# The place of the gate bias load in SyncE's order of issue

## What was changed

SyncE's load of the bias for the next block moves from the end of an odd iteration to a place ahead of the load of the raw rows and of the statistics' rows. Its wait (for the second add of the block) moves with it. The number of loads and their bytes stay as they were.

```diff
                     load_chunk(2)
                 if it % 2 == 0 and it // 2 + 1 < SLOTS + 1:
                     load_gk(it // 2 + 1)
+                if it % 2 and it // 2 + 1 < SLOTS:
+                    load_bias(it // 2 + 1)
                 if 1 <= it < FAR:
                     load_xr(it)
                 if it + 5 < TILES:
                     load_stats(it + 5)
-                if it % 2 and it // 2 + 1 < SLOTS:
-                    load_bias(it // 2 + 1)
             load_gk(SLOTS + 1)
```

## The program it belongs to

```
h = rms_norm(x, g_pre[l]) * (1.0 + scale) + shift
proj = h @ w_in[l]
...
la_f = (log_sigmoid(lr_f @ gk_up_fwd[l] + gk_bias_fwd[l]) / GLA_GATE_NORMALIZER)
la_b = (log_sigmoid(lr_b @ gk_up_bwd[l] + gk_bias_bwd[l]) / GLA_GATE_NORMALIZER)
o_f = gla_chunked(q, k, v, la_f, True)
o_b = flip(gla_chunked(flip(q), flip(k), flip(v), flip(la_b), False))
```

## Baseline

| | before |
|---|---|
| median of 3 runs | 590.48 us (588.66 to 601.77) |
| profiled execution | 592.0 us, span of its slowest core 590.4 us |
| spans of the 8 cores | 582.6 to 590.4 us |
| TensorE busy | 534.0 us (90%) |
| VectorE busy | 426.9 us (72%) |
| ScalarE busy | 326.7 us (55%) |
| chain that ended last | PE 68%; DVE 11%; issue 6%; ACT 6%; DMA 5% |

### Its profile

One profiled execution on the slowest core, in us unless ns is written; L12 is line 12 of the kernel. 1 busy time (PEld: TensorE's weight loads), 2 busy tenths in 40 slices (PEclk: granted clock), 3 DMA queues, 4 the chain that ended last, 5 costly groups with the idle time before them and its releaser, 6 DMA issues.

```text
span 590.4 us, 10434 instructions; the slowest of 8 cores (582.6 to 590.4 us)
## 1 busy us (share of the span) xinstructions
PE 534.0 (90%) x3364; PEld 468.9 (79%) x3364; DVE 426.9 (72%) x572; ACT 326.7 (55%) x504; POOL 225.4 (38%) x159
## 2 busy tenths in 40 slices
PE   2779887999999999977989889998999997999995
PEld 0337675878787878766689889998999997999995
DVE  0564657989898989768798986656555689759665
ACT  2224554858686868592666652345666544434352
POOL 1006002455463636465870742692000446724000
PEclk9786997999999999989999998999999998999998
DMA  7996343434342433362243323443433683695501
GB/s 221 332 344 198 102 140 109 140 113 142 108 144 107 143 108 113 113 230 72 71 137 130 129 72 122 165 154 133 143 97 118 215 286 131 235 336 226 209 7 72
DMA packets 19829, 91.03 MB, mean 154 GB/s; under 512 B 3248, under 2 KB 3248, under 8 KB 12992
## 3 DMA queue, kind: packets, MB, share of 16 engines
q1 hardware_dynamic: 18912, 85.12, 42.0%
q0 software_dynamic: 576, 4.19, 2.1%
q10 hardware_dynamic: 288, 1.05, 0.6%
HBM read 89.30 MB, written 1.05 MB: 153 GB/s over the span
## 4 chain that ended last, share of the span: by engine, by line
PE 68%; DVE 11%; issue 6%; ACT 6%; DMA 5%; SPq 1%; DVEq 1%; ACTq 0%
PE ps L693 11%; PE ps L695 10%; PE ps L694 10%; PE ps L672 4%; DMA ada_w<-ada 4%; PE ps L628 4%; PE ps L627 4%; PE ps L629 4%; PE ps L674 4%; PE ps L673 4%; DVE w_lo L1448 2%; PE ps L617 2%; PE ps L596 1%; DVE m_lo L1553 1%; PE ps L852 1%
## 5 line engine op out<-in xcount | busy, mean ns | idle before, releaser
L1448 DVE TENSOR_TENSOR w_lo<-stage,w_hi 128x1024 fp32r<-128x1024 f32 x82 | 130.8, 1620 | 43.5 <-ACT w_hi L1037 43.5
L1037 ACT ACTIVATE w_hi<-stage 128x1024 fp32r<-128x1024 f32 x82 | 85.3, 1056 | 101.8 <-PE ps L695 94.3
L693 PE MATMUL ps<-h_own_hi,w_hi 128*128 128x256 f32 (+1 forms) x384 | 110.8, 288 | 7.1 <-DVE w_lo L1448 6.3
L1895 POOL TENSOR_TENSOR m_sum<-m_sum,m_part 128x512 f32<-128x512 f32 x56 | 74.3, 1339 | 95.5 <-ACT m_part L1049 95.4
L695 PE MATMUL ps<-h_own_hi,w_lo 128*128 128x256 f32 (+1 forms) x384 | 109.0, 284 | 0.0
L694 PE MATMUL ps<-h_own_lo,w_hi 128*128 128x256 f32 (+1 forms) x384 | 109.0, 284 | 0.0
L693 PEld LDWEIGHTS ps<-h_own_hi,w_hi 128*128 128x128 f32 x384 | 73.1, 190 | 8.5 <-issue 8.4
L694 PEld LDWEIGHTS ps<-h_own_lo,w_hi 128*128 128x128 f32 x384 | 72.9, 190 | 0.3 <-issue 0.2
L695 PEld LDWEIGHTS ps<-h_own_hi,w_lo 128*128 128x128 f32 x384 | 73.1, 190 | 0.0
L672 PE MATMUL ps<-kw_hi,xn_hi 128*128 128x512 f32 x112 | 47.3, 423 | 11.5 <-ACT m_part L1049 5.3
L1049 ACT ACTIVATE m_part<-ps,scale_bwd 128x512 f32<-128x512 f32 x56 | 38.2, 682 | 29.4 <-DVE m_sum L1463 25.3
(11 more groups left out here) (262 smaller groups left out, 1408.7 us busy)
## 6 DMA issues: line engine op xcount, KB each, us to landing
stage<-chunks SPq DMA_DIRECT2D x41, 1024.0 KB, 5.5
xs<-xr SPq DMA_DIRECT2D x17, 512.0 KB, 4.9
ada_w<-ada SPq DMA_DIRECT2D x8, 1024.0 KB, 15.0
xt<-xt SPq DMA_DIRECT2D x16, 512.0 KB, 6.3
xr_s<-xr SPq DMA_DIRECT2D x13, 512.0 KB, 3.7
gate_w<-ada POOLq DMA_DIRECT2D x4, 1024.0 KB, 7.3
gk_in<-gk SPq DMA_DIRECT2D x9, 256.0 KB, 6.4
wk_in<-wk SPq DMA_DIRECT2D x4, 512.0 KB, 21.1
```

The source lines that it names most:

```text
L693: pe.matmul(bank, lhs[0], rhs[0], start=first, stop=False)
L1037: act.activation(w_hi[w_slot(n)][:, :, cols], stage[n % STAGES][:, :, cols], ACT.Copy).then_inc(chunk_hi, 1)
L1448: dve.tensor_tensor(w_lo[w_slot(n)][:, :, cols], stage[n % STAGES][:, :, cols], w_hi[w_slot(n)][:, :, cols].bitcast(F32), ALU.subtract).th ...
L1895: pool.tensor_tensor(m_sum[1][:, c, :], m_sum[1][:, c, :], m_part[n % 2][:, :], ALU.add).then_inc(m_bwd_added, 1)
```

## Timing with the edit

Run time went down by 0.59%.

The changed kernel is faster by 0.6%: its time over that of the kernel before is 0.9941, with a 95% interval of 0.9923 to 0.9959, so about 3.5 us of 590.48 us (0.0059 x 590.48), which makes 587.0 us. The profiled execution of the changed kernel took 586.16 us, with core spans of 579.1 to 584.6 us.

A forecast was written before the change was run, and what follows sets the result against it. It took VectorE's product of keys and decay to be bound by the last key matmul: 0.26 us gained, plus at most 0.3 us from ScalarE, so 0.3 to 0.6 us off 590.48 us; forecast 590.0 us, range 588.0 to 592.6 us.

The forecast's parts named there:

- the wait would vanish: First stage, second block's bias: load issued at about 72 us instead of 79.08 us, so VectorE's 4.19 us wait should vanish.
- what the wait was worth: VectorE's product of keys and decay, at 88.49 us, could start at 88.23 us at the earliest after the last key matmul: 0.26 us gained.
- the next step: Behind that product the rest of the chain, including TensorE's 4.11 us wait before 93.51 us, keeps its length.
- A low clock after an idle time of TensorE: Strongest slower case: bias transfer delays the next iteration's transposed tile, a second low-clock stretch costs 3 us, 593.5 us; no separate chance.
- the later blocks are worth little: Later odd iterations: VectorE waits for no bias on this core; loads behind go out under 0.5 us sooner, with nothing waiting.

## Looking back

### Why the prediction was wrong

It forecast 0.3 to 0.6 us of gain, 590.0 us with a range of 588.0 to 592.6 us; the kernel gained 3.5 us, and the 587.0 us that this makes lie below the range.

**Main cause.** In the first stage, SyncE issued the bias of the second block of tiles behind the raw rows, which had to wait for another buffer. The load left at 79.08 us and VectorE stood idle until 87.88 us for it (4.19 us on the slowest core, 1.71 to 4.19 us over the eight), and TensorE stood idle for the same time in front of its next products (4.11 us). With the load issued as soon as its buffer was free, at 72 us, the wait for the bias went on every core, and TensorE's idle time in front of those products fell from a mean of 2.86 us to 1.00 us. The time between the second and the fourth add of the bias fell from a mean of 28.48 us to 25.40 us. With that one load moved alone the kernel's ratio was 0.9951, with only the five later loads moved 1.0006, and with that one load issued later still the kernel was 0.48% slower. With that bias loaded early into a place of its own and every old load left where it was, there is no ratio of the whole chip, but among the four cores of one die whose clock stayed up the slowest took 0.995 of its time in the kernel before.

**Right: the wait would vanish.** The step that the add of the third tile would no longer wait for its bias came true on every core: no core of the changed kernel has idle time there that the bias load ended.

**Wrong: what the wait was worth.** The prediction held that VectorE's next instruction, the product of the keys with their decay at 88.49 us, was bound by the key matmul that starts at 87.84 us, so that 0.26 us could be gained. Those matmuls make the keys of the next tile. Its own keys, those of the tile before, were finished almost ten microseconds earlier. TensorE's timeline of the slowest core before shows where that group ends and the next one begins:

```profile
78.27 0.39 PE L633 MATMUL ps<-k_shift,two_rows 128*128 128x512 f32 x1
...
82.28 0.48 PE L640 MATMUL ps<-gk_split,lr_split 128*128 128x512 f32 x1 [1.52 <-DVE lr_split L1482]
82.60 0.39 PE L627 MATMUL ps<-wk_hi,h 128*128 128x512 f32 x1
...
88.06 0.39 PE L633 MATMUL ps<-k_shift,two_rows 128*128 128x512 f32 x1
```

L633 is the one line that closes a tile's keys, and its run at 78.27 us closed those that were needed. Nor was the matmul at 87.84 us the last of its own group: that is L633 at 88.06 us. In the changed kernel the product starts at 83.66 us on core 1, while the next tile's key matmuls go on until 87.78 us, which no kernel with that dependence could do. What did bound it was ScalarE's exponential, whose row in ScalarE's timeline before is:

```profile
84.19 0.58 ACT L983 ACTIVATE dec<-ps 128x512 f32<-128x512 f32 x1
```

It was done at 84.77 us. So the product could have started about 3.7 us sooner (88.49 less 84.77), not 0.26 us. With it went the next step, that TensorE's 4.11 us in front of its products stand behind this and keep their length: on this core nothing was left of them. Two instructions that touch in time, the last matmul's end and the product's start, had been taken for a dependence; the code says which tile each one works on, and the tile numbers differ by one.

**Missed: the clock as a gain.** A low clock after an idle time of TensorE was named only as the way to end slower, by 3 us. That did not come, and the low clock was already there before: on four of the eight cores idle times of 3.24 to 4.11 us were followed by 8.33 to 9.09 us from the first product to the fourth add, where the others and all cores of the changed kernel took 6.73 to 6.82 us. That is 0.90 us of the 3.08 us by which the mean from the second to the fourth add fell. With only the five later loads moved, all eight cores took 8.29 to 9.22 us there, so the share of the clock varies from one execution to the next.

**Missed: what ends the gain.** From the second to the fourth add the gain was 0.10 us on core 0 and 6.43 us on core 1. Once the bias is early, ScalarE can stand at the raw rows, and the exponential comes behind them in its order. ScalarE's timeline of core 0 in the changed kernel, then VectorE's:

```profile
84.30 1.15 ACT L975 ACTIVATE xn_hi<-xr_s,rstd 128x1024 fp32r<-128x1024 f32 x1 [2.66 <-DMA xr_s<-xr]
85.36 0.58 ACT L983 ACTIVATE dec<-ps 128x512 f32<-128x512 f32 x1
```

```profile
86.11 0.69 DVE L1376 TENSOR_TENSOR dec<-ps,dec 128x512 f32<-128x512 f32 x1 [2.42 <-ACT dec L983]
```

The chain that ended last has this for core 0, before and after, at the same point:

```profile
79.18 5.88 DMA gk_bias<-gkb
86.13 0.68 DVE dec L1376
```

```profile
78.44 5.73 DMA xr_s<-xr
```

The product started at 86.13 us before and at 86.11 us after on that core. The wait for the raw rows was 0 to 2.66 us over the cores of the changed kernel, against 0 to 2.24 us before. On core 0 before there was none, as the rows had landed by 82.39 us; whether the change itself makes them land later there is not shown.

**Right in the main: the later blocks are worth little.** The ten later iterations gained a mean of 0.34 us, and with only the five later loads moved the ratio was 1.0006. With the first load moved alone they took 141.11 us against 140.49 us in the full change, so once the first wait is gone the later moves may be worth 0.6 us; the ratios, 0.9951 and 0.9941, can't tell. That VectorE does not wait for later biases was said of one core only; on cores 2, 3, 4, 6 and 7 there were such waits, of up to 1.1 us.

### What to carry to other kernels

When a wait looks hidden behind a neighbour on another engine, look up in the code which item that neighbour works on, and find the row that really fulfils the condition; in a pipelined loop the row next to it in time often belongs to the next item. In a queue served in order, put a load whose buffer is already free ahead of one whose buffer is not. Take the largest wait of each core, not of the slowest core alone, and see which load would be waited for next: that limits how much of the wait comes back.

### What the runs showed of the hardware beside that

The wait for one load scatters from core to core and, on one core, from one execution to the next by more than an issue slot, which was 0.47 us (78.61 to 79.08 us). With the same place of the second block's load the wait was 1.71 to 4.19 us over the cores in the kernel before and 1.94 to 4.33 us in the kernel with only the later loads moved; on core 0 it was 1.71 and 2.94 us, on core 3 3.25 and 2.18 us. The means, 2.92 and 3.14 us, lay close together, and the ten iterations behind stayed within 140.4 to 141.1 us on all cores of both.

A stall can cost more than its length: on core 1 of the kernel before, the 4.11 us of TensorE's idle time were followed by 2.3 us (9.09 less 6.76) for the same matmuls at a lower granted clock. Its length does not tell when this happens. Idle times of 1.93 and 2.16 us (cores 6 and 3, later loads moved) were followed by 8.35 and 8.34 us from the first product to the fourth add, idle times of 2.80 and 2.52 us (core 6 before, core 0 of the changed kernel) by 6.82 and 6.73 us.

The bias loads landed sooner where they went out apart from the other loads: on core 1 the seven bias loads took a median of 5.4 us from issue to landing before and 3.3 us in the changed kernel.
